# A decoder layer on eight cores: both query weight units serve the first two passes from one load

## The edit

The units `U_Q` and `U_Q + 1` are no longer units of pass 1. While pass 0 holds each of them, the four query chunks of pass 1 are computed right after the four of pass 0, and the buffer comes free after those. The x of pass 1 is asked for at the key/value unit of pass 0, ahead of the load of the first query unit. The stretch `begin(1)` between the mixers of pass 0 and of pass 1 has 14 dense entries and not 22; the log steps and the attention steps of the sample tokens are dealt over these, and the last two groups of log steps run in the mixers of pass 1. Four tiles of pass 0 change their places, a gap of 1 KB a partition is added ahead of `bufA` of the later passes, and one wait is added ahead of the first log step of pass 1. The DRAM conversions hang on other units.

```diff
         else:
-            (u0, q0), (u1, q1) = queries(0), queries(1)
-            dense = [[(st, k) for k in ku + kd[0:1]], [(st, kd[1])]] + [[(st, k)] for k in kv]
-            dense += [[(st, k) for k in u0 + q0[0:1]]] + [[(st, k)] for k in q0[1:]] + f_unit(st, 2) + f_unit(st, 3)
-            dense += [[(st, k) for k in u1 + q1[0:1]]] + [[(st, k)] for k in q1[1:]]
+            dense = [[(st, k) for k in ku + kd[0:1]], [(st, kd[1])]] + [[(st, k)] for k in kv] + f_unit(st, 2) + f_unit(st, 3)
             a, b = ln_steps(0), ln_steps(4)
-            logs = {1: a[0], 2: a[1], 5: a[2], 8: a[3], 11: a[4], 14: b[0], 15: b[1], 18: b[2], 20: b[3]}
-            kets = {6: 0, 9: 1, 12: 2, 15: 3}
-            sample = {7: ("sats", 0), 10: ("sata", 0), 12: ("sats", 1), 16: ("sata", 1), 18: ("str",), 19: ("keep2",)}
+            logs = {0: a[0], 1: a[1], 3: a[2], 5: a[3], 7: a[4], 10: b[0], 11: b[1], 13: b[2]}
+            kets = {4: 0, 6: 1, 8: 2, 10: 3}
+            sample = {2: ("sats", 0), 5: ("sata", 0), 6: ("sats", 1), 9: ("sata", 1), 12: ("str",), 13: ("keep2",)}
...
-            put(st, *b[4])
             return
         weave(st, [[("ket", h)] for h in range(4)], [])
-        (u0, q0), (u1, q1) = queries(0), queries(1)
-        weave(st, [u0 + q0[0:2], q0[2:4], u1 + q1[0:2], q1[2:4]], ln_steps(4))
+        logs = ln_steps(4)
+        for half in range(2):
+            u, q = queries(half)
+            put(st, *u, *q[0:2], *logs.pop(0), *q[2:4])
+            put(1, *q[0:2])
+            put(st, *logs.pop(0))
+            put(1, *q[2:4])
+        put(st, *logs.pop(0))
...
         for n in range(4):
-            back[n].append(("ket", 4 + n))
+            back[2 * n if st == 1 else n].append(("ket", 4 + n))
+        if st == 1:
+            tail = ln_steps(4)
+            back[0] = tail[3] + back[0]
+            back[2] = tail[4] + back[2]
...
-CONVERT = {(1, ("unit", at)): [(u, half) for half in range(2)] for at, u in zip((U_Q, U_F + 2, U_F + 3, U_Q + 1, U_O), CONVERTED)}
+CONVERT = {(1, ("unit", at)): [(u, half) for u in us for half in range(2)]
+           for at, us in ((U_KV, CONVERTED[0:1]), (U_F + 2, CONVERTED[1:3]), (U_F + 3, CONVERTED[3:4]), (U_O, CONVERTED[4:5]))}
...
+                    if (st, i) == (1, 0):
+                        pe.wait_ge(*G["xT1"].at(1))
                     chunk(w[U_Q + i // 4], i % 4, lambda k: x[:, k, q0:q1], q1 - q0, RING_D, ("q", st, i), G["qT"], (st, i), G["mm_q"].up(st, i))
-                    used(st, U_Q + i // 4, G["mm_q"], st, i)
+                    used(0 if st == 1 else st, U_Q + i // 4, G["mm_q"], st, i)
...
                     if h == 0 and st == 1:
                         dve.wait_ge(*G["wst3"].at(0, U_HI))
+                        dve.wait_ge(*G["mm_hgO"].at(0, 3, 1))
...
                     i = INDEX[st, s[1]]
+                    if st == 0 and s[1] == U_KV:
+                        load_x(1)
                     if i in NEXT and UNITS[NEXT[i]] in CAST:
                         load(NEXT[i])
                     if st == 0 and s[1] == U_Q + 1:
                         pool.dma_start(out=masks[:], in_=masks_d[:, :, :]).then_inc(*G["c_masks"].dma())
-                    if st == 0 and s[1] == U_Q + 1:
-                        load_x(1)
```

More of the change, by code:

```diff
@@ L137, in begin @@
         else:
-            (u0, q0), (u1, q1) = queries(0), queries(1)
-            dense = [[(st, k) for k in ku + kd[0:1]], [(st, kd[1])]] + [[(st, k)] for k in kv]
-            dense += [[(st, k) for k in u0 + q0[0:1]]] + [[(st, k)] for k in q0[1:]] + f_unit(st, 2) + f_unit(st, 3)
-            dense += [[(st, k) for k in u1 + q1[0:1]]] + [[(st, k)] for k in q1[1:]]
+            dense = [[(st, k) for k in ku + kd[0:1]], [(st, kd[1])]] + [[(st, k)] for k in kv] + f_unit(st, 2) + f_unit(st, 3)
             a, b = ln_steps(0), ln_steps(4)
-            logs = {1: a[0], 2: a[1], 5: a[2], 8: a[3], 11: a[4], 14: b[0], 15: b[1], 18: b[2], 20: b[3]}
-            kets = {6: 0, 9: 1, 12: 2, 15: 3}
-            sample = {7: ("sats", 0), 10: ("sata", 0), 12: ("sats", 1), 16: ("sata", 1), 18: ("str",), 19: ("keep2",)}
+            logs = {0: a[0], 1: a[1], 3: a[2], 5: a[3], 7: a[4], 10: b[0], 11: b[1], 13: b[2]}
+            kets = {4: 0, 6: 1, 8: 2, 10: 3}
+            sample = {2: ("sats", 0), 5: ("sata", 0), 6: ("sats", 1), 9: ("sata", 1), 12: ("str",), 13: ("keep2",)}
             for n in range(len(dense)):
                 puts(dense[n])
-                if n == 1:
+                if n == 0:
                     put(0, ("keep",))
@@ L537, in _build @@
             ct0 = [rg[:, 2372 + 128 * i:2500 + 128 * i] for i in range(2)]
+            sp_("gap", [128, 512], BF16)
             bufA = sp_("bufA", [128, 14336], BF16)
@@ L568, in _build @@
             Q["enb"] = [rg[:, 2560 + 640 * i:3200 + 640 * i] for i in range(2)]
-            bufA = ss("bufA", [128, 5632], BF16)
-            Q["qq"] = bufA[:, 2048:3584].rearrange("p (h m t) -> p h m t", h=8, t=192)
-            Q["k_dT"] = bufA[:, 3584:5632].rearrange("p (k t) -> p k t", t=256)
+            ss("gap0", [128, 4096], BF16)
+            Q["k_dT"] = ss("k_dT", [128, 8, 256], BF16)
             Q["keT"] = ss("kb", [128, 8, 640], BF16)
             wbuf.append(ss("wbuf3", [128, 8, 512], BF16))
-            ss("gap0", [128, 2560], BF16)
+            Q["qq"] = ss("qq", [128, 8, 1, 192], BF16)
             xmT = ss("xmT", [128, 8, 32], BF16)
-            ss("gap1", [128, 512], BF16)
+            ss("gap1", [128, 1280], BF16)
             Q["ke"] = ss("ke", [128, 5, 8, 128], BF16)
@@ L1662, in load @@
                     sp.wait_ge(*G[f"wst{SLOT[st - 1, u]}"].at(st - 1, u))
+                elif st == 2 and u in (U_Q, U_Q + 1):
+                    sp.wait_ge(*G[f"wst{SLOT[0, u]}"].at(0, u))
                 sp.dma_start(out=wbuf[n][:].rearrange("p k c -> p (k c)"), in_=Wb_d[u]).then_inc(*G[f"wb{n}"].dma(st, u))
```

## The computation

```python
z = x @ w_in                       # queries, keys, values, HGRN2 q / forget / input, gates: 7680 columns
qa, ka, va, hq, hf, hi, hg, ga, gb = split_columns(z)
o_attn, _ = attn_fn(qa, ka, va)    # window 128, 16 meta tokens, a sink per head
f = lb + (1.0 - lb) * sigmoid(hf)  # "log steps": cumulated decay of f, exp(b), exp(-b)
q, k, log_f = silu(hq), 1.0 - f, log(f)
o_hg, _ = hgrn_fn(q, k, hi, log_f) # chunked gated linear recurrence
merged = sigmoid(ga) * o_attn + sigmoid(gb) * rms_norm(o_hg) * silu(hg)
x = layer_norm(ALPHA * x + merged @ w_out)
h = gelu(causal_conv3(u)) * val    # u, val = split(x @ w_up)
x = layer_norm(ALPHA * x + h @ w_down)
```

## The kernel as it stood

| | us |
|---|---|
| median of 3 runs | 1433.26 (1430.18 to 1433.79) |
| profiled execution, its own time | 1426.7 |
| its span, slowest core (7) | 1425.7 |
| spans of the eight cores | 1414.6 to 1425.7 |
| TensorE busy in the span | 1260.2 (88%) |
| VectorE busy | 949.3 (67%) |
| ScalarE busy | 730.3 (51%) |
| bytes moved by the DMA engines of the core | 247.01 MB, mean 173 GB/s |

### One profiled run, no edit

How to read it: one execution, slowest core, us unless ns; L and a number is a source line. 1 busy time by engine, 2 the same in 40 slices (tenths; PEclk the granted TensorE clock), 3 DMA queues, 4 the chain that set the end, 5 groups by cost and what they waited for, 6 DMA issues and landing times.

```text
span 1425.7 us, 26980 instructions; the slowest of 8 cores (1414.6 to 1425.7 us)
## 1 busy us (share of the span) xinstructions
PE 1260.2 (88%) x8436; PEld 629.2 (44%) x8436; DVE 949.3 (67%) x1913; ACT 730.3 (51%) x1286; POOL 218.1 (15%) x277
## 2 busy tenths in 40 slices
PE   3878879988999998789998999979999987976996
PEld 1544434444444444344443444434554443433442
DVE  1545664786566677586996676766887576785645
ACT  2565667634555457436654467426564446524520
POOL 1220230102001220213432210001001120000002
PEclk9899999999999999999999999999999999988998
DMA  9999999896789972655987862533333466332442
GB/s 149 217 219 219 197 177 199 206 230 175 182 204 216 199 226 100 205 178 178 262 253 217 212 173 92 205 114 116 123 119 130 148 129 196 125 121 103 148 153 114
DMA packets 63242, 247.01 MB, mean 173 GB/s; under 512 B 5232, under 2 KB 25968, under 8 KB 40384
## 3 DMA queue, kind: packets, MB, share of 16 engines
q1 hardware_dynamic: 51184, 197.73, 41.6%
q0 software_dynamic: 11920, 47.55, 22.9%
HBM read 241.01 MB, written 60.97 MB: 212 GB/s over the span
## 4 chain that ended last, share of the span: by engine, by line
PE 59%; DVE 13%; DMA 11%; issue 8%; ACT 4%; POOL 3%; DVEq 1%; SPq 0%; ACTq 0%; POOLq 0%
PE pb L658 28%; PE pb L665 16%; PE pb L989 9%; DMA ss_wbuf<-W 5%; DMA sb_wbuf<-Wb 3%; DVE sb_stat L1250 2%; DMA sb_wbuf<-W 2%; DVE sb_S L1393 1%; DMA Wb<-ss_wbuf 1%; POOL sb_rs L1566 1%; PE pb L675 1%; DVE sp_x L1440 1%; POOL sb_rs L1564 1%; PE pb L702 1%; DVE sp_rg L1438 1%
## 5 line engine op out<-in xcount | busy, mean ns | idle before, releaser
L658 PE MATMUL pb<-sp_ke,sb_wbuf 128*128 128x512 bf16 x1408 | 318.8, 380 | 5.9 <-DVE sp_kb L1421 1.5
L658 PEld LDWEIGHTS pb<-sp_ke,sb_wbuf 128*128 128x128 bf16 x1408 | 133.6, 98 | 156.7 <-issue 10.6
L665 PE MATMUL pb<-sb_wbuf,sp_xTb 128*128 128x512 bf16 (+1 forms) x576 | 136.3, 385 | 9.8 <-DVE sp_bufA L1450 6.5
L665 PE MATMUL pb<-sb_wbuf,sb_xTb 128*128 128x512 bf16 (+1 forms) x576 | 129.6, 374 | 0.9 <-ACT sb_v_st L1080 0.6
L1216 ACT ACTIVATE sp_rg<-pb 128x512 f32<-128x512 f32 x88 | 52.6, 598 | 124.7 <-PE pb L658 123.6
L1100 ACT ACTIVATE sb_tg<-pb 128x512 f32<-128x512 f32 x108 | 64.3, 595 | 99.9 <-PE pb L665 96.0
L989 PE MATMUL pb<-sb_wbuf,sb_xe 128*128 128x512 bf16 x448 | 99.0, 379 | 3.8 <-DMA sb_wbuf<-W 2.2
L1355 DVE TENSOR_TENSOR sb_xe<-sb_xe,sb_masks 128x512 bf16<-128x512 bf16 x136 | 55.1, 425 | 67.1 <-ACT sb_xe L1131 64.5
L665 PE MATMUL pb<-sb_wbuf,sp_kb 128*128 128x512 bf16 x352 | 87.9, 397 | 12.2 <-DVE sp_x L1450 6.1
L658 PE MATMUL pb<-sb_xTb,sb_wbuf 128*128 128x512 bf16 x384 | 92.7, 393 | 3.3 <-ACT sp_bufA L1143 1.9
L1564 POOL TENSOR_SCALAR sb_rs<-sb_mv 128x1 f32<-128x1 f32 x35 | 21.6, 617 | 416.0 <-DVE sb_mv L1252 415.9
(11 more groups left out here) (278 smaller groups left out, 2245.7 us busy)
## 6 DMA issues: line engine op xcount, KB each, us to landing
sb_wbuf<-Wb SPq DMA_DIRECT2D x110, 1024.0 KB, 6.1
sb_wbuf<-W POOLq DMA_DIRECT2D x29, 1024.0 KB, 12.1
Wb<-sb_wbuf SPq DMA_DIRECT2D x27, 1024.0 KB, 11.1
sb_xe<-xtok SPq DMA_DIRECT2D x34, 256.0 KB, 5.7
y<-sp_x SPq DMA_DIRECT2D x16, 512.0 KB, 3.1
Wb<-W POOLq DMA_DIRECT2D x10, 512.0 KB, 14.2
sp_bufA<-s SPq DMA_DIRECT2D x10, 512.0 KB, 5.7
hs<-sp_bufA SPq DMA_DIRECT2D x10, 512.0 KB, 5.3
```

The source lines that it names most:

```text
L658: ins = pe.matmul(pb[b][:, 0:n], lhsT=w[:, k, c4 * 128:(c4 + 1) * 128], rhs=rhs(k), start=(k == 0), stop=(k == 7))
L665: ins = pe.matmul(pb[b][0:m, a:512], lhsT=lhs(k), rhs=w[:, k, a:512], start=(k == 0), stop=(k == 7))
```

## Measured

New time over old: 1.0054, so slower.

The kernel got slower: 1439.47 us, median of 5 runs, against 1431.13 us for the kernel before in runs beside it, a ratio of 1.0054 with a 95% interval of 1.0037 to 1.0072, that is 5 to 10 us more. One of the 5 runs took 1525.62 us with one die at a lower granted clock; the ratio leaves it out.

A forecast was written before the change was run, and what follows sets the result against it. Weight transfers were taken to set the pace up to about 90 us, mostly TensorE in the later stretch. 7 us gained, less 4 for waits and log steps, plus 2 for the clock, about 5 us: 1428 us, range 1420 to 1436 us.

The forecast's parts named there:

- The x of pass 1 asked for ahead of the first query load delays the weights by 4.9 us: Start of pass 0: 1 MB of x at 215 GB/s makes the later query and input weights land an estimated 4.9 us late.
- The delay by the x is covered by the moved chunks, the 7.2 us that TensorE waited are filled, and the input unit starts 7.5 us later: Query and input units of pass 0: moved chunks cover x's 4.9 us and fill 7.2 us of waiting; input unit 7.5 us later.
- The shortened stretch gives back the 14.6 us, less 3 us of waits and 1 us for the log steps in the mixers: From 144 to 205 us: 14.6 us of matmuls leave; about 3 us more TensorE waits, perhaps 1 us for log steps.
- A steadier TensorE holds its clock and gains 2 us: In the stretch: a steadier TensorE may hold its granted clock, 0.86 and 0.90, a little higher, worth perhaps 2 us.
- The two reloads that vanish are worth nothing: Two reloads of 1 MB vanish, which no wait of TensorE shows as a saving.
- VectorE and ScalarE set the pace of the shortened stretch wholly: Strongest way to slower: none of the 14.6 us returns, 7.5 us of delay stay, 1441 us; slower by over 0.3%: 0.17.

## Review

### Why the prediction was wrong

The forecast was 1428 us, 5 us faster; the kernel took 1439.47 us, 5 to 10 us more than before.

**Main cause.** The change moved 14.6 us of query matmuls (eight chunks, each 512 token columns of pass 1 against part of a query weight unit) from a place where they were hidden to a place where only half of that time is. At the old place, ahead of the mixers of pass 1, the pace is set by a chain of waits, mainly between ScalarE and VectorE (the log steps, with the attention of the sample tokens between them). The stretch from the end of the input unit of pass 0 to the first attention step of pass 1 took 89.8 us with the chunks in it and 89.4 us without. With seven eighths of the matmuls of these chunks cut out of the kernel before, the time stayed the same (ratio 1.0001, 0.9972 to 1.0029) and the stretch lost 2.0 us. At the new place, together with the x of pass 1 that is asked for early, they made the input unit of pass 0 start 12.4 us later: the x alone, in front of the query weights, costs 6.5 us there, and seven eighths of the chunks' matmuls 6.9 us. Of the 12.4 us, 10.0 us are still there at the first attention step of pass 1.

**Step by step.**

- *The x of pass 1 asked for ahead of the first query load delays the weights by 4.9 us.* The mechanism was right and the term too small: moved alone, the x made the input unit start 6.5 us later and the first attention step 6.0 us later. The Trainium skill, "DMA: Bandwidth & Descriptors", section "Issuing engines are not separate DMA queues", says that transfers run on the same 16 DMA engines and interleave, whoever issues them. The trace agrees: between 30 and 110 us of the kernel before, 1 MB weight stores that SyncE issued took a median of 16.7 us to land and 1 MB weight loads that GpSimd issued 21.6 us, at the same time and with the DMA engines fully busy (share 1.00 from 75 to 100 us). So 1 MB put in front held back every load behind it.
- *The delay by the x is covered by the moved chunks, the 7.2 us that TensorE waited are filled, and the input unit starts 7.5 us later.* This step failed first: the forecast took the delay by the x as covered, at no cost, and nothing covered it. The chunks use the first query weights, and the early x is asked for ahead of them, so the whole delay fell ahead of the work that was to cover it. TensorE waited 7.76 us for the first query unit and started it 6.2 us later than before (on core 7). The later waits were filled as forecast, but the input unit came 12.4 us later: 6.2 us by the x, and the chunks less the filled waits. With x asked for behind the first query load it came 5.2 us sooner than that, and the typical core (the median of the eight spans of an execution) took 1425.8 us and not 1431.5 us.
- *The shortened stretch gives back the 14.6 us, less 3 us of waits and 1 us for the log steps in the mixers.* This step failed and decided the sign. The stretch gave back 0.4 us. The forecast read 33 us of VectorE and 33 us of ScalarE work in 50 us as room, but the two work in turns: ScalarE waits for the scan on VectorE, VectorE for the tanh and the exponential on ScalarE. Their busy shares don't show the length of that chain. With the 8 switches of ScalarE's function table taken out (1.28 us each, 10.2 us in all) the stretch fell from 89.4 to 79.7 us, and the slowest core took as long as before (ratio 0.9997, 0.9975 to 1.0019). In the last 27 us ahead of the first attention step five switches were worth 6.5 us on every core. So ScalarE lay on the chain there, though it was only 61% busy over the stretch. That the last log steps run into the mixers doesn't matter: with them put back the stretch took 89.8 us.
- *A steadier TensorE holds its clock and gains 2 us.* The reverse happened. (The 0.86 that the forecast names beside the 0.90 belongs to 75 to 100 us; the stretch had 0.90 and 0.89.) With less work and the same length of time the granted clock went from 0.90 and 0.89 (150 to 200 us) to 0.83 and 0.84, and from 0.93 to 0.71 in the 25 us after. TensorE's busy time in the stretch fell by 9.8 us only (76.1 to 66.3 us) for 14.6 us of work removed.
- *The two reloads that vanish are worth nothing.* The bytes moved fell by 2 MB, and no wait of TensorE shows a gain.

The forecast named the other ending, "VectorE and ScalarE set the pace of the shortened stretch wholly", and gave it 1441 us. That is what happened in the stretch, and all slower endings together had a chance of only 0.17. That 1441 us is so near 1439.47 us is partly luck: it counts 7.5 us of delay at the input unit where the traces show 12.4 us, and the typical core took 12 us more, not 8. The profile held a hint of the chain. These are the waits of core 7 from 144 to 207 us of the kernel before (total, times, longest, in us):

```profile
DVE sp_gt L1272 <- ACT sp_gt L1029: 9.4, 3, 4.8
DVE sp_gt L1309 <- ACT sp_rg L1039: 5.7, 4, 1.9
ACT L1035 <- DVE sp_rg L1278: 6.1, 4, 3.2
ACT sp_rg L1035 <- DVE sp_rg L1278: 3.7, 2, 2.3
```

VectorE waited for the tanh (first line) and for the exponential (second) on ScalarE, and ScalarE for the scan on VectorE (the other two).

What stays open: the traces show the delays up to the first attention step of pass 1, but two kernels that repair the front half gained less in time. With seven eighths of the moved chunks' matmuls cut at their new place the ratio to before was 1.0067 (1.0031 to 1.0103), and with x asked for behind the first query load 1.0047 (1.0007 to 1.0086); by the slowest core neither can be told from the 1.0054 of the kernel after. By the typical core (the median of the eight spans of an execution) both took 1426 us where the kernel after took 1431.5 us in another batch, so some 5.5 us of the loss lie in the front half. But both stay 8 us above the kernel before, while their first attention steps of pass 1 come only 1.3 and 5.3 us later than before. Some microseconds are lost behind that step, and no run shows where.

On the table switches, the Trainium skill, "ScalarE: Activation LUTs", section "What ACT_TABLE_LOAD costs", gives about 1283 ns for the load and about 1380 ns for a drain, 2.66 us for every switch to a different set. The trace agrees on the load (1.28 us). It doesn't show the drain as a cost here: five switches fewer made 6.5 us, 1.3 us each. Where ScalarE worked right up to the switch, the next tanh started 2.11 us after the start of the instruction ahead of the switch and 0.70 us after it without the switch, 1.41 us for all of it. Where ScalarE waited for VectorE's scan, it waited 2.06 us ahead of a switch and 2.07 us at the same step without one.

### What to carry to other kernels

Before work is moved off a stretch, ask whether it sets the length there: follow the chain from one fixed event to the next, and don't add up busy shares, since two engines that take turns can pace a stretch while each is busy for about 60 to 66% of it. Where they do, look for what lies on the chain, here switches between tanh and ln/exp, before moving matmuls around it. When work is moved to fill a wait for transfers, see which transfer the work itself needs and what the change puts ahead of it; a filler that sits behind the delayed load covers nothing.

### What the runs showed of the hardware

- Taking matmuls away lowered TensorE's granted clock for those that remained: with seven eighths of the query chunks' matmuls cut from the kernel before, it was 0.75 and 0.73 from 150 to 200 us where it had been 0.90 and 0.89 (core 7). TensorE's busy time in the stretch fell by 9.8 us (76.1 to 66.3 us) for 12.8 us of work.
- A switch of ScalarE's function table cost 1.3 us of elapsed time in a stretch where ScalarE was busy only 61% of the time: five switches of 1.28 us fewer made the last 27 us 6.5 us shorter on each of the eight cores.
- 1 MB of transfers put ahead of the weight loads, with the DMA engines full, made the work behind these loads start 6.5 us later (99.4 against 92.9 us) and the typical core take 4.2 us more.
